# RWKV-7 input and gates as one stage with another order of tiles, with the keys scaled and their factors made on ScalarE

### What is the reference?

```python
def _rwkv7_mix(cols, conv_fn, s0, w0, w2, a0, a2, g2, k_k, k_a, r_k, ...):
    r, k, v, wd, ad, gd = cols
    r, k, v = split(conv_fn(concatenate([r, k, v])), 3)
    kk = heads(k * k_k)
    kk = kk / maximum(sqrt(sum(kk * kk, axis=-1)), 1e-12)
    for d in range(2):                                  # forward and backward
        w = -softplus(-(w0[d] + tanh(wl) @ w2[d])) - 0.5
        decay = exp(-exp(w))
        a_flat = sigmoid(a0[d] + al @ a2[d])
        kd = k * (1.0 + (a_flat - 1.0) * k_a)
        y, s = _rwkv7_scan(r, decay, kd, v, -kk, kk * a, s0[d], d == 1)
        bonus.append(sum(r * kd * r_k) * v)
    ...
```

### Which lines change?

The two stages become one. The tiles 0 to 3 stand for the forward direction and 4 to 7 for the backward one; the eight backward products follow the last projection in `RW_JOBS`, under the same rule of four pairs of banks. ScalarE multiplies the convolved keys by `k_k` ahead of the squares, and makes the factor `k_a * a + (1 - k_a)` of each direction and tile, so that VectorE only multiplies it with the key. VectorE no longer follows the list: it has its own order, in which the second projection of the "x" kind comes later, the gain of the norm is applied between the first convolutions, and the running sums follow right behind the convolutions 0 and 1. GpSimd has no work in either version of these stages.

```diff
-        rwkv_in(nc, m, rwp, TwoNorms(m, 4, (2, 0), COL["gfin"]), gates, lambda sp: load_rwkv_gates(sp, m, io, {**gates, **masks}))
-        rwkv_gates(nc, m, gates)
+        rwkv_in(nc, m, io, rwp, TwoNorms(m, 4, (2, 0), COL["gfin"]), {**gates, **masks})
...
-RW_JOBS = [("c", 4), ("c", 5), ("c", 6), ("s", 0), ("c", 7), ("s", 1), ("x", 12), ("s", 2), ("x", 13), ("s", 3),
-           ("c", 0), ("w", 0), ("a", 0), ("c", 1), ("w", 1), ("a", 1), ("c", 2), ("w", 2), ("a", 2), ("c", 3), ("w", 3), ("a", 3),
-           ("c", 8), ("c", 9), ("c", 10), ("c", 11), ("x", 14)]
-def rwkv_in(nc, m, feed, norm, gates, loads):
-    st, s = stage(nc, "rwp", Norm.SEMS + TwoNorms.SEMS + "mm cv own t sq sum pw lg rt act pg sw sa kn ka cu t1 kd ex ea ep en be",
-                  feed.sems)
+RW_JOBS = [("c", 4), ("c", 5), ("c", 6), ("s", 0), ("c", 7), ("s", 1), ("x", 12), ("s", 2), ("s", 3), ("c", 0), ("w", 0), ("w", 1),
+           ("x", 13), ("w", 2), ("w", 3), ("c", 1), ("a", 0), ("a", 1), ("c", 2), ("a", 2), ("a", 3), ("c", 3),
+           ("c", 8), ("c", 9), ("c", 10), ("c", 11), ("x", 14)] + [(kind, n) for n in range(4, 8) for kind in "wa"]
+def rwkv_in(nc, m, io, feed, norm, early):
...
+    factor = kd + [k_hat[6], k_hat[7], flat[:, 12, :], flat[:, 13, :]]
...
+                    pe.wait_ge(s["act"], 1 if kind == "w" else 2)
+                    rows = slice(i // 4 * 64, i // 4 * 64 + 64)
                     w, x = (w2, flat[:, 12, :]) if kind == "w" else (a2, flat[:, 13, :])
-                    lhsT = w[0:64, i * P:(i + 1) * P]
-                    pe.matmul(ps[:, 2 * b, :], lhsT, x[0:64, 0:LAT], start=True, stop=True)
-                    pe.matmul(ps[:, 2 * b + 1, 0:CTX], lhsT, x[0:64, LAT:T], start=True, stop=True).then_inc(s["pg"], 1)
+                    lhsT = w[rows, i % 4 * P:(i % 4 + 1) * P]
+                    pe.matmul(ps[:, 2 * b, :], lhsT, x[rows, 0:LAT], start=True, stop=True)
+                    pe.matmul(ps[:, 2 * b + 1, 0:CTX], lhsT, x[rows, LAT:T], start=True, stop=True).then_inc(s["pg"], 1)
...
+            def factors(n):
+                act.wait_ge(s["sa"], n + 1)
+                act.wait_ge(s["kb"], 1)
+                c = COL["k_a"] + n % 4
+                act.activation(factor[n], r_hat[n], ACT.Identity, scale=cols[:, c:c + 1], bias=less[:, n % 4:n % 4 + 1]
+                               ).then_inc(s["kf"], 1)
...
+                    act.wait_ge(s["cv"], place["c", 4 + i][1])
+                    c = COL["k_k"] + i
+                    act.activation(kk[:, i, :], flat[:, 4 + i, :], ACT.Identity, scale=cols[:, c:c + 1], bias=m["misc"][:, 2:3]
+                                   ).then_inc(s["t"], 1)
                     act.wait_ge(s["t"], i + 1)
                     act.activation(sq[:, i, :], kk[:, i, :], ACT.Square).then_inc(s["sq"], 1)
...
-                if job == ("c", 0):
+                if job == ("c", 1):
                     roots()
                 if kind in "wa":
+                    if job == ("w", 4):
+                        act.wait_ge(s["mm"], len(tiles))
...
+                    if kind == "a" and i < 4:
+                        factors(i)
...
+                        for n in range(4):
+                            exps(n)
...
+            for n in range(4, 8):
+                factors(n)
+            for n in range(4, 8):
+                exps(n)
...
+            dve.tensor_scalar(less, cols[:, COL["k_a"]:COL["k_a"] + 4], -1.0, 1.0, MUL, ADD).then_inc(s["kb"], 1)
...
+                dve.scalar_tensor_tensor(oo, x[:, 1:CTX], col(0, 1), oo, MUL, ADD).then_inc(s["cv"], 1)
+            def floor(p):
+                b = RW_JOBS.index(("s", p)) % 4
+                dve.wait_ge(s["sum"], p + 1)
+                dve.tensor_scalar(rs[:, p, :], pair_banks(ps, b, T), 1e-24, None, ALU.max).then_inc(s["pw"], 1)
+            def sums(n):
+                dve.wait_ge(s["sw"], n + 1)
+                running_sum(dve, m["rst64"], a_hat[n], k_hat[n], n // 4).then_inc(s["cu"], 1)
+                dve.wait_ge(s["cu"], n + 1)
+                dve.tensor_tensor(a_hat[n], k_hat[n], a_hat[n], SUB).then_inc(s["ex"], 1)
+            def keyed(n):
+                dve.wait_ge(s["sa"], n + 1)
+                if n < 4:
+                    dve.wait_ge(s["kn"], n + 1)
+                dve.tensor_tensor(b_hat[n], r_hat[n], kk[:, n % 4, :], MUL).then_inc(s["ka"], 1)
+            def keys(n):
+                k, t = flat[:, 4 + n % 4, :], kd[n] if n < 4 else flat[:, n, :]
+                dve.wait_ge(s["kf"], n + 1)
+                dve.tensor_tensor(t, factor[n], k, MUL).then_inc(s["kd"], 1)
+            def bonus(p):
+                z, k = bon[:, p, :], flat[:, 4 + p, 0:LAT]
+                dve.wait_ge(s["kd"], p + 5)
+                own.link(dve.tensor_tensor(z, k, kd[p][:, 0:LAT], ADD))
+                c = COL["r_k"] + p
+                dve.scalar_tensor_tensor(z, z, cols[:, c:c + 1], flat[:, p, 0:LAT], MUL, MUL)
+            def decayed(n):
+                dve.wait_ge(s["ea"], n + 1)
+                dve.scalar_tensor_tensor(a_hat[n], kk[:, n % 4, :], -1.0, a_hat[n], MUL, MUL)
+                rh = r_hat[n][:, 0:LAT]
+                dve.wait_ge(s["ep"], n + 1)
+                dve.tensor_tensor(rh, rh, flat[:, n % 4, 0:LAT], MUL)
+            def grown(n):
+                dve.wait_ge(s["en"], n + 1)
+                dve.tensor_tensor(b_hat[n], b_hat[n], k_hat[n], MUL)
+                dve.tensor_tensor(k_hat[n], k_hat[n], kd[n] if n < 4 else flat[:, n, :], MUL)
             for p in range(4):
+                conv(4 + p)
+                norm.own(dve, 2 * p)
+                norm.own(dve, 2 * p + 1)
             for p in range(4):
+                floor(p)
+            conv(0)
+            sums(0)
+            sums(1)
+            conv(1)
+            sums(2)
+            sums(3)
             for p in range(4):
+                normal(p)
+            for p in (0, 2):
+                conv(2 + p // 2)
+                for n in (p, p + 1):
+                    keyed(n)
+                    keys(n)
+            for p in (0, 2):
+                conv(8 + p // 2)
+                for n in (p, p + 1):
+                    decayed(n)
+                    grown(n)
+            conv(10)
+            conv(11)
+            sums(4)
+            sums(5)
+            for n in (4, 5):
+                keys(n)
+                bonus(n - 4)
+                keyed(n)
+            sums(6)
+            sums(7)
+            decayed(4)
+            grown(4)
+            for n in (6, 7):
+                keys(n)
+                bonus(n - 4)
+                keyed(n)
+            for n in (5, 6, 7):
+                decayed(n)
+                grown(n)
```

More of the change, by code:

```diff
@@ L2149 @@
 RW_SCRATCH = [(RW_R, 8 * T), (RW_WD, 2 * T), (RW_T1, T), (OFF["rst64"], T), (RW_Y + 4 * LAT, 4 * T - 4 * LAT)]
-RW_JOBS = [("c", 4), ("c", 5), ("c", 6), ("s", 0), ("c", 7), ("s", 1), ("x", 12), ("s", 2), ("x", 13), ("s", 3),
-           ("c", 0), ("w", 0), ("a", 0), ("c", 1), ("w", 1), ("a", 1), ("c", 2), ("w", 2), ("a", 2), ("c", 3), ("w", 3), ("a", 3),
-           ("c", 8), ("c", 9), ("c", 10), ("c", 11), ("x", 14)]
-def rwkv_in(nc, m, feed, norm, gates, loads):
-    st, s = stage(nc, "rwp", Norm.SEMS + TwoNorms.SEMS + "mm cv own t sq sum pw lg rt act pg sw sa kn ka cu t1 kd ex ea ep en be",
-                  feed.sems)
+RW_JOBS = [("c", 4), ("c", 5), ("c", 6), ("s", 0), ("c", 7), ("s", 1), ("x", 12), ("s", 2), ("s", 3), ("c", 0), ("w", 0), ("w", 1),
+           ("x", 13), ("w", 2), ("w", 3), ("c", 1), ("a", 0), ("a", 1), ("c", 2), ("a", 2), ("a", 3), ("c", 3),
+           ("c", 8), ("c", 9), ("c", 10), ("c", 11), ("x", 14)] + [(kind, n) for n in range(4, 8) for kind in "wa"]
+def rwkv_in(nc, m, io, feed, norm, early):
+    st, s = stage(nc, "rwp", Norm.SEMS + TwoNorms.SEMS + "mm cv own t sq sum pw lg rt act pg sw sa kb kn ka cu kf kd ex ea ep en",
+                  {**feed.sems, "gw": early["gw"]})
     ps, at, cols = m["ps"], m["at"], m["cols"]
@@ L2166, in rwkv_in @@
     rs, sq = at(RW_B_HAT[0], 4, T), at(RW_K_HAT[0], 4, T)
-    a_hat, r_hat, b_hat, k_hat = (at(which[0], 4, T) for which in (RW_A_HAT, RW_R_HAT, RW_B_HAT, RW_K_HAT))
+    a_hat, r_hat, b_hat, k_hat = ([at(which[n // 4] + n % 4 * T, T) for n in range(8)]
+                                  for which in (RW_A_HAT, RW_R_HAT, RW_B_HAT, RW_K_HAT))
     kd = [at(o, T) for o in RW_KD]
+    factor = kd + [k_hat[6], k_hat[7], flat[:, 12, :], flat[:, 13, :]]
     w2, a2 = rwkv_gate_weights(m)
     last = at(RW_LAST, 2, 4, RW_NC)
+    bon = at(RW_BON, 4, LAT)
+    less = m["misc"][:, 16:20]
     taps = [(dr, dc) for dr in (-1, 0, 1) for dc in (-1, 0, 1) if (dr, dc) != (0, 0)]
@@ L2177, in rwkv_in @@
     place.update({("x", 12 + j): ("act", j + 1) for j in range(3)})
-    place.update({("w", p): ("sw", p + 1) for p in range(4)})
-    place.update({("a", p): ("sa", p + 1) for p in range(4)})
+    place.update({("w", n): ("sw", n + 1) for n in range(8)})
```

(132 more changed lines are left out.)

### What did one profiled run look like?

The page is one execution under the profiler, slowest core; times in us unless marked ns, Lnnn a source line. Parts: engine busy times, 40 slices in busy tenths (PEclk is TensorE's granted clock), DMA queues, the critical chain, the costliest instruction groups (busy, mean ns, idle before and its releaser), DMA issues. The chain is left out here.

```text
span 3500.5 us, 65405 instructions
## 1 busy us (share of the span) xinstructions
PE 3205.6 (92%) x26090; PEld 2120.6 (61%) x26090; DVE 1487.0 (42%) x3032; ACT 980.5 (28%) x1996; POOL 824.2 (24%) x757
## 2 busy tenths in 40 slices
PE   7999999999999999999999577769988899999987
PEld 3467555555555687787864366645775465666643
DVE  2325534345223554345357844444455333333324
ACT  3213322221011433222123255444322122222212
POOL 2202322225210024335410000004311233333320
PEclk9999999999999999999999699989999999999999
DMA  5610134212211004532211000001102799999997
GB/s 212 216 47 20 73 155 170 96 60 72 66 52 43 25 25 169 216 133 94 87 61 36 1 3 4 4 33 49 61 28 83 263 365 348 358 362 359 350 393 290
DMA packets 87709, 479.79 MB, mean 137 GB/s; under 512 B 16626, under 2 KB 20594, under 8 KB 41280
## 3 DMA queue, kind: packets, MB, share of 16 engines
q1 hardware_dynamic: 71792, 442.84, 34.1%
q0 software_dynamic: 15696, 33.79, 3.0%
HBM read 463.72 MB, written 29.36 MB: 141 GB/s over the span
## 5 line engine op out<-in xcount | busy, mean ns | idle before, releaser
L1040 PE MATMUL psum<-arena 128*128 128x384 f32 (+1 forms) x2464 | 674.7, 434 | 6.1 <-ACT arena L613 4.9
L1040 PEld LDWEIGHTS psum<-arena 128*128 128x128 f32 x2464 | 463.5, 189 | 221.6 <-issue 22.9
L871 PE MATMUL psum<-arena 128*128 128x256 f32 (+1 forms) x1904 | 510.6, 430 | 21.9 <-PEq L3415 9.2
L871 PEld LDWEIGHTS psum<-arena 128*128 128x128 f32 x1904 | 362.8, 191 | 170.2 <-issue 26.0
L3938 PE MATMUL psum<-arena 128*64 128x256 f32 x3072 | 352.4, 378 | 15.0 <-DMA arena<-exp_w_in 14.3
L3938 PEld LDWEIGHTS psum<-arena 128*64 128x64 f32 x3072 | 232.0, 134 | 160.2 <-issue 53.4
L466 POOL TENSOR_TENSOR arena<-arena 128x512 f32<-128x512 f32 x74 | 98.4, 1330 | 897.4 <-POOLq L2044 266.2
L1168 DVE SCALAR_TENSOR_TENSOR arena<-arena 128x511 f32<-128x511 f32 (+1 forms) x264 | 177.0, 712 | 138.4 <-ACT arena L1146 135.3
L475 POOL TENSOR_TENSOR arena<-arena 128x512 f32<-128x512 f32 (+1 forms) x82 | 125.0, 1524 | 446.8 <-PE psum L1040 245.5
L1118 ACT ACTIVATE arena<-psum 128x384 f32<-128x384 f32 (+1 forms) x176 | 76.3, 436 | 510.5 <-PE psum L1040 510.1
L2786 ACT ACTIVATE arena<-psum 128x256 f32<-128x256 f32 (+2 forms) x456 | 158.1, 359 | 169.5 <-PE psum L2582 111.9
(11 more groups left out here) (506 smaller groups left out, 4904.0 us busy)
## 6 DMA issues: line engine op xcount, KB each, us to landing
arena<-exp_w_in SPq DMA_DIRECT2D x207, 1024.0 KB, 12.7
arena<-w_mod_r_in SPq DMA_DIRECT2D x72, 1024.0 KB, 6.7
arena<-w_ffn_up_in SPq DMA_DIRECT2D x44, 1024.0 KB, 4.8
arena<-w_ffn_down_in SPq DMA_DIRECT2D x32, 704.0 KB, 4.1
arena<-yrows SPq DMA_DIRECT2D x8, 2048.0 KB, 24.4
arena<-w_hgrn_in SPq DMA_DIRECT2D x10, 1024.0 KB, 4.8
arena<-w_even_in_in SPq DMA_DIRECT2D x8, 1024.0 KB, 7.0
arena<-w_in_in SPq DMA_DIRECT2D x15, 512.0 KB, 3.3
```

Source lines behind the costliest of these rows:

```text
L871: mm = pe.matmul(pair_bank(ps, q, x, h), lhsT[:, k, :], rhs[:, k, :], start=(k == 0 and x in (1, 2, 7)), stop=(k == KH - 1), skip_group_ch ...
L1040: return pe.matmul(pair_bank(ps, q, x, h), feed.weights(m, q, x)[:, k, :], b.moving(x)[:, k, :], start=(k == 0 and x in (1, 2, 7)), stop=( ...
```

### How long did it take before?

| | |
|---|---|
| median of 3 runs | 3502.86 us (3499.81 to 3504.32) |
| the profiled execution | 3502.26 us, span 3500.5 us |
| busy over the span | PE 92%, DVE 42%, ACT 28%, POOL 24% |
| `rwkv_in`, first to last convolution instruction on DVE | 1795.5 to 1957 us |
| `rwkv_gates`, to its last DVE instruction | 2001.7 us |
| 1796 to 1930 us | granted clock 1.00 |

### What was predicted before the run?

VectorE was taken to bound both stages: 4.9 + 12.8 and about 1 us make 19 us won up to the last convolution, less a 5 us longer tail, so -14 us. Predicted 3489 us, range 3479 to 3499 us.

### What happened to the run time?

New time over old: 1.0014, so close to no change.

The kernel became slightly slower: 3508.86 us (median of 20 runs, 3500.26 to 3512.14) against 3503.74 us (20 runs of the kernel before), a ratio of 1.0014 with a 95% interval of 1.0007 to 1.002. The forecast was 3489 us.

A forecast was written before the change was run, and what follows sets the result against it.

The forecast's parts named there:

- VectorE bounds both stages.: Both stages before the boundary: VectorE sets the time, busy for 26.1 of the 28 us before the boundary.
- The waits for the sums all but vanish, and the waits for convolutions 0 and 1 cost about what such waits cost before: Before the last convolution: VectorE's 12.8 us wait for sums of squares nearly goes; convolution waits stay some 8 us.
- 4.9 us of work fall away: Up to the last convolution: VectorE loses scaling of four key tiles, 2.5 us, and their factors' first instruction, 2.4 us.
- The tail behind the last convolution gets 5 us longer: Behind the last convolution: VectorE idles about 12 us for backward products, less the barrier's 5.1 and factor instructions' 2.4 us.
- The strongest way to the other side: TensorE's order makes VectorE wait for convolutions 0, 1, 8 as long as for the sums: 3508 us; slower had 0.06.

### Why was the prediction wrong?

**The main cause.** The stage, from its first convolution to the first instruction of the scan on VectorE, lost 3.7 us (211.1 for 207.4), where 14 were to be won. Up to the convolution of the second receptance tile (tile 1) it is TensorE's queue that sets the time, in both kernels, and not VectorE: TensorE stood still for 3.4 of the 77.7 us up to there before the change, and for 2.8 of 81.3 us after it. So work taken from VectorE, and waits moved about in its order, gained nothing there. What the change added, two waits on ScalarE's order, was paid in full: 2.8 us where ScalarE scales the keys ahead of the squares that TensorE waits for, which the forecast did not have, and 8.7 us where it makes the backward factors last, which it had. With both taken out again, and all else of the change kept, the stage took 199.7 us, which is 7.7 us less than before the change.

**"VectorE bounds both stages."** This is the step that failed: time was to be won wherever VectorE is given less to do or less to wait for, and TensorE's queue had no term in the sum. VectorE's busy share of the 28 us just ahead of the boundary was true of that stretch alone. From the first convolution to the last TensorE was busy for 144.9 of 161.4 us before and 149.5 of 160.7 us after. I had read a matmul's pace from its mean duration: 0.593 us for 512 columns and 0.378 us for 256 make 7.8 us for a tile of eight steps. But each fp32 matmul of the program is two instructions in the trace, and the steps start 1.30 us apart, so the tile takes 10.3 us. The durations overlap and are not a pace; the starts are. The Trainium skill says of the profiler, in "Perfetto Trace Analysis", the summary of the profiler window, that TensorE's window reaches from the start of its prefetch to an estimated end; the trace agrees in that its durations overlap: 1.02 us is shown for a pair whose successor starts after 0.86. In "FP8 and Floating Point Precision", the notes on TensorE's precision, it gives true FP32 four passes through the array; 512 columns in 0.86 us at 2.4 GHz are 2064 cycles, four a column, so the trace agrees here too.

**"The waits for the sums all but vanish, and the waits for convolutions 0 and 1 cost about what such waits cost before": 12.8 + 1 us to be won.** The two waits for convolutions 0 and 1 were put at 8 us; they came to 17.2, against 5.9 before. The forecast had also read the projections' wait as 9.0 us ahead of the last convolution, of which 3.2 lie ahead of the first one, and had left those 5.9 us out. VectorE's idle time between the first and the last convolution rose from 28.9 to 33.0 us. The sums did improve, from 12.8 to 7.0 us, but the wait for the 512-wide projections grew from 5.9 to 17.2. Of that, 11.3 us stand in front of tile 1, because a projection tile that only ScalarE reads, 10.3 us on TensorE, had been moved from ahead of tile 0 to ahead of tile 1. Tile 1 began 81.3 us after the first convolution instead of 77.7: two more small products stand ahead of it (2.8 us), two sums ran in part at half clock (1.7 us), and TensorE's waits for ScalarE were 0.7 us shorter. With that projection moved behind tile 1 the 11.3 us went and 10.2 us came back in front of tile 2, so that the stretch up to the last convolution was 1.0 us shorter. Of the 10.2 us, 5.9 are the queue, in which the wait only changes its place; 4.3 are a pause of TensorE and the half clock that followed it there.

**"4.9 us of work fall away": right in size, worth little.** VectorE's busy time fell by 4.8 us. Half of it, the scaling of the keys, lay where VectorE waits for TensorE anyway. With the scaling given back to VectorE the stretch up to the last convolution was 2.8 us shorter, not 2.5 us longer. What did count is the work behind tile 1, where VectorE is the bound: 79.4 us instead of 83.8, since two running sums had moved ahead of it (the normalisation of the keys went the other way) and the factors were made elsewhere. Tile 1's delay of 3.6 us ate all but 0.8 us of that.

**"The tail behind the last convolution gets 5 us longer": right in its size.** It grew by 4.3 us (44.8 to 49.0). The barrier's 5.1 us went, four short instructions went, and VectorE waited 11.0 + 1.3 us, where 12 were forecast. The six backward products came 2.56 us apart at a granted clock of 0.50, as forecast. TensorE had idled only 6.2 us, not long as I wrote, yet the clock had reached half by then. Two runs show what the wait is made of. With ScalarE making two factors as soon as their inputs were there, the tail fell by 8.7 us, at the same half clock. With TensorE kept busy through its 6.2 us of idling, it fell by 7.7 us, with ScalarE's order untouched. The Trainium skill, "TensorE: Matmul & The Clock Gate", the part on the clock gate, puts it that "the default state is throttled, and activity releases the throttle"; the run with idle products agrees, with a granted clock of 1.00 in the four microseconds in which it was 0.54 without them.

**The strongest way to the other side** was named as 3508 us, with the order of TensorE's queue making VectorE wait as long as before. The time came out there, and the mechanism was of that kind: the order of TensorE's queue gave back what the sums had won, and the longer tail stayed. Of the three waits that it named, for convolutions 0, 1 and 8, the one for convolution 8 did not come. It got a chance of 0.06, because the pace of TensorE's tiles had been read 2.5 us too short, and by that pace its queue had slack.

**What stays open.** The medians differ by 5.1 us (ratio 1.0014, 1.0007 to 1.002) and the stages by 3.7. The remaining 1.4 us weren't traced to a cause; the unchanged scan behind the stage took between 344.6 and 362.0 us in the eight kernels profiled, and in the changed one TensorE was idle in it for 7 us less than before and busy for 6 us more, at a granted clock of 0.92 for 0.94. Why the clock fell behind a pause of 0.99 us, and why TensorE's idle time in the scan differs, is open.

### What carries over to other kernels?

Take an engine's pace from the starts of its instructions, not from their mean duration, and add up the whole queue of each engine over the stretch before calling one of them the bound. Here TensorE was busy for 90% of the time up to the last convolution, and for 74.2 of the 77.7 us up to tile 1; there most of a wait taken away in one place came back in another. An operation handed to an engine that looks idle (ScalarE, 34 us busy of 161) stands in that engine's order, and costs its delay wherever another engine waits for what comes behind it; so make each result as soon as its inputs exist, not in a tidy loop at the end. Where small products follow a pause of TensorE, look at the granted clock in the rows: here they took twice as long after 6.2 us of idling.

### What did the runs show of the hardware that I had not expected?

The same scan took 357.0 us in the changed kernel and 350.9 us with seven idle matmuls added to TensorE's stream ahead of it, at a place where nothing waits for them; the stretches in which TensorE stood still with no releaser in the profile, up to 2.4 us each, fell from 24 (32.1 us) to 15 (23.9 us) in their largest group. With the seven matmuls at another place ahead of the scan they fell to 14 (23.8 us). By the medians the first of these kernels was faster than the one before (0.9986, 0.9976 to 0.9995) although its stage was 3.8 us longer. The scan's start found the clock at 0.50 in all of them. So in a long stream of small matmuls 6 to 8 us can go with seven matmuls more ahead of it; by what mechanism isn't shown.

Within that scan the granted clock differs from one profiled execution to the next as well: TensorE was busy for 261.8 us at a mean of 0.95 and for 270.8 us at 0.91, in two kernels whose scan has the same instructions. A change of less than some 9 us elsewhere can't be judged by the time of one execution alone.

The granted clock also fell about 2 us behind a pause of TensorE of 0.99 us (0.57 and 0.58 in the two stretches of 4 us from there on), while in the kernel before two pauses of 1.72 us in the same stage left the products behind them at full pace. Two kernels in one of which the clock falls and in the other not can thus differ by 2.6 us in a single tile.
